# The last output item of block 2's first layer in two halves of tokens

## The edit

In layer 0 the fourth item is no longer made with 512 columns: TensorE makes the 256 columns of `x` for both banks of the pair, then those of the context for its first bank in `M[1]`, then the sums of squares, then the context's second bank in `M[2]`. VectorE adds the two `x` parts when they are made, makes the feed-forward's input with a wait for each chunk of the context's second bank, and adds the two context parts behind `shifted_h`; the last of these additions frees the pair of banks. A semaphore is renamed from `first_bank` to `part_made`. Layer 1 is as before.

```diff
# TensorE
-                for i in range(4):
+                for i in range(4 if last else 3):
                     form2_b(item + WOVEN_ITEMS[layer]["out", 0, i], split2(pos + 31 + i), ...)
+                if not last:
+                    w, it = split2(pos + 34), item + WOVEN_ITEMS[layer]["out", 0, 3]
+                    bank = start_item(it)
+                    for half in range(2):
+                        tokens = slice(T * half, T * half + T)
+                        for b in range(2):
+                            for k in range(KD):
+                                out_ = M[1 + b][:, 0:T] if half else bank[b][:, 0:T]
+                                mm = products3(out_, w, slice(k * PC + 128 * b, k * PC + 128 * b + 128),
+                                               (y2_up[:, k, tokens], y2_low[:, k, tokens]), k == 0, k == KD - 1)
+                                if (half, b) == (1, 1):
+                                    mm.then_inc(part_made if k < KD - 1 else gemm_filled, 1)
+                            if half == 0:
+                                mm.then_inc(part_made, 1)
+                            elif b == 0:
+                                seam_sums(n_norm, layer)
 ...
-                seam_sums(n_norm, layer)
                 if last:
+                    seam_sums(n_norm, layer)
# VectorE, shifted_h
                 for c in range(KD):
+                    if f.n == 2 * DEPTH and c < KD - 1:
+                        dve.wait_ge(part_made, next(parts_made))
+                    elif f.n == 2 * DEPTH:
+                        filled(dve, f.item - 1)
                     whole_part(f, c, shift, 0)
                     if c >= 2:
                         low_part(f, c - 2)
# VectorE, the four output items of a layer
+                def last_out(half, b):
+
+                    it, m = item + WOVEN_ITEMS[layer]["out", 0, 3], 6 + b
+                    return dve.scalar_tensor_tensor(out=xT[:, half, m, :], in0=M[1 + b][:, 0:T] if half else pair[it % 2][b][:, 0:T],
+                                                    scalar=modded(16)(m, half), in1=xT[:, half, m, :],
+                                                    op0=ALU.mult, op1=ALU.add)
+
                 for n in range(4):
+                    if n == 3 and not last:
+                        for b in range(2):
+                            dve.wait_ge(part_made, next(parts_made))
+                            last_out(0, b).then_inc(first_half_added, 1)
+                        continue
                     residual(item + WOVEN_ITEMS[layer]["out", 0, n], 1, halves_of(layer), modded(16), n, n == 3,
                              first_half_added)
 ...
                 f = ffn2[2 * layer]
                 shifted_h(f, n_norm, shifts[0])
+                if not last:
+                    last_out(1, 0)
+                    last_out(1, 1).then_inc(pair_free[(item + WOVEN_ITEMS[layer]["out", 0, 3]) % 2], 1)
                 n_norm += 1
```

More of the change, by code:

```diff
@@ L684, in program @@
         silu_ready, hid_whole_ready = sem("silu_ready"), sem("hid_whole_ready")
-        x_half, first_bank = sem("x_half"), sem("first_bank")
+        x_half, part_made = sem("x_half"), sem("part_made")
         sq_sum_step, r_ready, gate_scaled, glu_scaled = (sem(n) for n in (
@@ L2059, in form2_b @@
                     if by_bank and (b, k) == (0, n_k - 1):
-                        mm.then_inc(first_bank, 1)
+                        mm.then_inc(part_made, 1)
                 if part == parts - 1:
@@ L2964, in ffn @@
                         else:
-                            dve.wait_ge(first_bank, next(first_banks))
+                            dve.wait_ge(part_made, next(parts_made))
                             add_half(0, 0).then_inc(x_half, 1)
@@ L2999, in glu_gated @@
                 dve.tensor_tensor(out_ap, gl, src, ALU.mult).then_inc(pair_free[it % 2], 1)
-            first_banks = iter(range(1, 64))
+            parts_made = iter(range(1, 64))
             def residual(item, n_items, halves, gain, first=0, by_bank=False, added=None):
@@ L3582, in _ @@
                 low_of(32)
-                for n in range(4):
+                def last_out(half, b):
[3 more added lines that the diff above has]
+                                                    op0=ALU.mult, op1=ALU.add)
+                for n in range(4):
+                    if n == 3 and not last:
+                        for b in range(2):
+                            dve.wait_ge(part_made, next(parts_made))
+                            last_out(0, b).then_inc(first_half_added, 1)
+                        continue
                     residual(item + WOVEN_ITEMS[layer]["out", 0, n], 1, halves_of(layer), modded(16), n, n == 3,
```

## The program it belongs to

```python
for l in range(DEPTH):
    last = l == DEPTH - 1
    ...
    x = x + g1 * merge(br_a, br_b, br_c, gates, w_out[l])          # y @ w_out
    x = x + g2 * swiglu(modulate(rmsnorm_2(x, norm2_g[l]), sh2, sc2), w_ffn_in[l], w_ffn_out[l])
    if not last:
        ...
        xc = xc + cg1 * merge(cbr_a, cbr_b, cbr_c, gatesc, w_out[l])
        xc = xc + cg2 * swiglu(modulate(rmsnorm_2(xc, norm2_g[l]), csh2, csc2), w_ffn_in[l], w_ffn_out[l])
```

## Baseline

| what | value |
|---|---|
| time, median of 3 runs | 2611.05 us (2610.19 to 2611.32) |
| profiled execution, its own time | 2619.01 us |
| its span in the trace | 2617.2 us |
| PE busy | 2587.1 us, 99% of the span |
| DVE busy | 1979.4 us, 76% |
| ACT busy | 1266.0 us, 48% |
| PE on the chain that ended last | 89% |

### One profiled run, no edit

One profiled execution on the slowest core, in us unless ns is written; L12 is line 12 of the kernel. 1 busy time (PEld: TensorE's weight loads), 2 busy tenths in 40 slices (PEclk: granted clock), 3 DMA queues, 4 the chain that ended last, 5 costly groups with the idle time before them and its releaser, 6 DMA issues.

```text
span 2617.2 us, 38588 instructions
## 1 busy us (share of the span) xinstructions
PE 2587.1 (99%) x16110; PEld 2239.9 (86%) x16110; DVE 1979.4 (76%) x2586; ACT 1266.0 (48%) x1617; POOL 603.9 (23%) x420
## 2 busy tenths in 40 slices
PE   8999999999999999999999999999999999999998
PEld 7889779888889878988898777788888899888887
DVE  8867686997987687786998645458778779866884
ACT  5545555444444645544433544544544443665543
POOL 4311011331420010232006301124313203411430
PEclk9999999999999999999999999999999999999999
DMA  8565676667666668456233322255555534445653
GB/s 255 182 192 180 204 239 196 230 214 240 234 228 214 204 198 258 162 192 193 81 93 97 85 65 65 65 161 193 177 193 193 177 114 133 125 126 153 216 178 102
DMA packets 430308, 445.47 MB, mean 170 GB/s; under 512 B 13983, under 2 KB 417560, under 8 KB 430134
## 3 DMA queue, kind: packets, MB, share of 16 engines
q1 hardware_dynamic: 426728, 436.80, 52.1%
q0 software_dynamic: 2400, 5.40, 1.0%
q10 hardware_dynamic: 1006, 0.79, 0.1%
HBM read 441.79 MB, written 1.17 MB: 169 GB/s over the span
## 4 chain that ended last, share of the span: by engine, by line
PE 89%; DVE 4%; issue 3%; ACT 1%; DMA 1%; POOL 1%; SPq 0%; ACTq 0%; DVEq 0%; POOLq 0%
PE bank L2084 31%; PE bank L2044 24%; PE bank L2088 16%; PE bank L2037 6%; PE bank L2079 3%; PE bank L2380 1%; PE bank L2619 1%; PE bank L2610 1%; PE bank L2287 1%; DVE R L3418 1%; DMA bias_na<-rpb_scratch 1%; DVE lower L845 1%; PE bank L2477 1%; PE bank L2494 0%; DMA ring<-in_w_in 0%
## 5 line engine op out<-in xcount | busy, mean ns | idle before, releaser
L1329 ACT ACTIVATE upper<-ring 128x2048 fp32r<-128x2048 f32 (+1 forms) x237 | 441.9, 1867 | 622.6 <-PE bank L2088 615.4
L2769 DVE TENSOR_TENSOR lower<-ring,upper 128x2048 fp32r<-128x2048 f32 (+1 forms) x237 | 587.8, 2481 | 158.4 <-ACT upper L1329 158.1
L2084 PE MATMUL bank<-h_pair,upper 128*128 128x512 f32 x2464 | 606.6, 393 | 8.7 <-DVE h_pair L2823 4.6
L2084 PEld LDWEIGHTS bank<-h_pair,upper 128*128 128x128 f32 x2464 | 455.8, 189 | 100.3 <-issue 8.8
L2088 PE MATMUL bank<-h_pair,lower 128*128 128x256 f32 x2464 | 339.7, 284 | 0.0
L2044 PE MATMUL bank<-h_up,lower 128*128 128x512 f32 (+1 forms) x1280 | 337.5, 347 | 0.4 <-DVE h_low L2836 0.4
L2088 PEld LDWEIGHTS bank<-h_pair,lower 128*128 128x128 f32 x2464 | 325.3, 192 | 11.4
L2084 PE MATMUL bank<-hid_pair,upper 128*128 128x512 f32 x1232 | 297.6, 392 | 0.0
L2044 PEld LDWEIGHTS bank<-h_up,lower 128*128 128x128 f32 x1280 | 223.7, 189 | 46.8 <-issue 17.1
L2084 PEld LDWEIGHTS bank<-hid_pair,upper 128*128 128x128 f32 x1232 | 225.7, 188 | 43.2
L1075 POOL TENSOR_TENSOR A<-A 128x512 f32<-128x512 f32 x77 | 186.2, 2418 | 288.6 <-ACT A L1378 288.6
(11 more groups left out here) (394 smaller groups left out, 4337.9 us busy)
## 6 DMA issues: line engine op xcount, KB each, us to landing
ring<-in_w_ffn_in SPq DMA_DIRECT2D x153, 1024.0 KB, 5.1
ring<-in_w_ffn_out SPq DMA_DIRECT2D x56, 1024.0 KB, 5.1
ring<-in_w_mix_in SPq DMA_DIRECT2D x48, 1024.0 KB, 5.4
ring<-in_w_in SPq DMA_DIRECT2D x42, 1024.0 KB, 5.3
ring<-in_w_mod SPq DMA_DIRECT2D x32, 1024.0 KB, 5.6
ring<-in_w_ffn_out SPq DMA_DIRECT2D x28, 768.0 KB, 4.6
ring<-in_w_mix_out SPq DMA_DIRECT2D x16, 1024.0 KB, 8.0
xT<-in_w_mod SPq DMA_DIRECT2D x32, 512.0 KB, 6.0
```

What stands on the lines that cost most here:

```text
L1329: act.activation(f.upper(p)[:, 0:n], slot[:, 0:n], ACT.Copy).then_inc(up_ready, 1)
L2084: pe.matmul(bank[:, 0:2 * T], up[:, cols], x_pair.rearrange("p e t -> p (e t)"), start=first, stop=False)
L2769: dve.tensor_tensor(f.lower(p)[:, 0:n], slot[:, 0:n], f.upper(p)[:, 0:n].bitcast(F32), ALU.subtract)\
```

## Timing with the edit

About level: a run takes 0.14% more time than it did.

The changed kernel took 2614.09 us, the median of 20 runs (2610.67 to 2617.49), against 2610.74 us of the kernel before (2608.98 to 2612.52) beside it: a ratio of 1.0014, 95% interval 1.0008 to 1.0021, so 2.1 to 5.5 us longer.

The account below looks back on a forecast made before the run. TensorE was taken as the bound. The second piece coming 1.1 us later, after a 4.6 us wait that consumes the 3.6 us lead, plus 1.6 us of slow resumption gave +2.7 us: 2613.6 us, between 2608.0 and 2616.0.

Parts of the forecast that it names:

- a sum of 2.7 us: Net loss forecast at the feed-forward's start: second piece 1.1 us later, plus 1.6 us if TensorE resumes slowly.
- the work for `x` in front gives the input earlier: Before the feed-forward: normalized input begins 2.35 us earlier, the 2.30 us idle is covered, first piece starts 1.8 us earlier.
- The lead: At the end of the feed-forward's first piece: 3.6 us earlier than before, then lost at the second piece.
- 96 products of 256 columns cost little more than 48 of 512: Last output item: at 0.119 against 0.228 us per product, it grows from 10.9 to 11.4 us.
- the pair is free too late: Feed-forward's second piece: context additions behind both weight splits free its banks at 1756.2, a wait of 4.6 us.
- The clock's price: Feed-forward, after the wait: if TensorE resumes as slowly as after the 2.30 us idle, another 1.6 us go.

## Review

### Why the prediction was right, and which term was too small in the trace

The change made the kernel 3.35 us slower (2.1 to 5.5), where a sum of 2.7 us was forecast, and the cause is the forecast one. The feed-forward's second piece (the product with the second 256 columns of its weights) uses the pair of banks of the last output item. That pair was freed only by the context's additions, which VectorE made after two weight splits. TensorE, the engine that bounds the kernel, stood idle for 4.84 us there and resumed at the lower clock. With the pair freed by the second addition for `x`, the last that reads it, and the work in the order of the change, both went, and the kernel took 2608.43 us beside 2609.84 of the kernel before. With the late release alone put into the kernel before, it took 2615.66 us beside the same 2609.84.

Point by point, in durations of the traces, counted from VectorE's first addition of the third output item, which is the same in all the kernels:

- That the work for `x` in front gives the input earlier was right. The preparation began 2.3 us sooner (10.86 instead of 13.18 us behind that addition; 2.35 was forecast), the idle time of 2.30 us went, and the first piece ran in 5.64 us at a granted clock of 1.00 instead of 7.41 us at 0.74. Its end came 18.84 us behind that addition (1747.21 - 1728.37). In the run with the late release alone, which up to there is the kernel before at a clock like that of after, it came at 22.24 (1749.87 - 1727.63). The lead is 3.4 us; 3.6 was forecast.
- That 96 products of 256 columns cost little more than 48 of 512 was right: the last bank's 24 took 2.88 us, 0.120 each, as products of 256 columns in the feed-forward had taken before (0.119).
- That the pair is free too late was right, and the wait near its size: 4.84 us against 4.6. Part of the rest is that the second split's piece of weights landed later: its transfer starts when the last output item ends, and that item, which now has the sums of squares inside it, ends 13.20 us behind the addition instead of 10.85. ScalarE waited 0.54 us for the piece, VectorE 0.16 us for ScalarE.
- The clock's price was too small for the execution that was traced: 1.6 us were put in, from what the first piece had lost after an idle time of 2.30 us. After 4.84 us the 16 products took 6.59 instead of 3.65 us, 2.94 more. With added products in the wait, so that TensorE was idle for 0.31 us only, the same 16 took 3.90 us at a clock of 1.00.

Two numbers of the forecast do not follow from its own working. What the first piece had lost is 7.4 - 5.6 = 1.8 us, not 1.6, and 2.7 us on 2611.05 give 2613.75 us, not 2613.6. Neither changes what it says.

The sum by the traces is thus 4.84 - 3.4 + 2.94 = 4.4 us, inside the measured 2.1 to 5.5 but above its middle. The 2.94 us are from one execution, and the clock was not the same in all: of the 20 executions of the changed kernel the 11 with a mean granted clock of 0.998 have a median of 2613.84 us, the 9 at 0.996 or 0.997, the traced one of 2615.79 us among them, one of 2615.96. With the late release alone, after a wait of 3.44 us, the same 16 products lost 1.70 us, and with that price the sum would be 3.1. So what a typical execution pays for the clock at this place is not shown, and it can lie nearer to the forecast's 1.6 than 2.94 does. The Trainium skill, "TensorE: Matmul & The Clock Gate", section "Terms", gives the penalty as the time under the throttle multiplied by the lost share of the clock. The trace agrees nearly: 6.59 us at a mean of 0.57 lose 6.59 x 0.43 = 2.8 us, and 2.94 were measured.

What stays open is why freeing the pair early brings only 1.4 us over the kernel before (between 4.2 us gained and 0.5 us lost). The lead is 3.4 us; of it 0.52 us go into a wait of the third piece for VectorE's reads of the first piece's banks, which come behind the splits and additions, and 0.29 us into the products behind that wait (3.94 us for 16 instead of 3.65). At the end of the third piece the trace still leads that of the kernel before by 2.7 us (30.81 instead of 33.48 us behind the addition). Where the other 1.3 us go no run shows; they are within the interval.

### What to carry to other kernels

When work is moved behind other work on an engine with slack, look at what its last instruction releases: here two additions that nobody needed soon carried the signal that frees a pair of banks, and it turned a lead of 3.4 us into a loss. Give the signal to the last instruction that touches the shared buffer, not to the last of the group. And price an idle time of TensorE as the wait and the slow products behind it: here 2.94 us came on top of 4.84 in the traced execution, and 1.70 on top of 3.44 with the late release alone.

### What the runs showed of the hardware

- The slow clock came at different places after the idle times, as seen in one execution of each kernel. After 2.30 us, in the kernel before, the stretch from 1745.40 to 1748.68 us still had a granted clock of 0.95, and that from 1748.68 to 1752.06, with TensorE busy throughout, 0.50, the level of 1.2 GHz. In the changed kernel it fell within the wait of 4.84 us: TensorE still stood idle from 1751 to 1752 us, and the clock was at 0.50 there and from the first product on (1752.05 to 1756.00). After 0.52 us, in the kernel with the pair freed early, it stayed at 1.00, the level of 2.4 GHz. The slow stretch need not follow the idle time at once, so it can be taken for another trouble of the work that it hits.

```profile
1751.00:1752.00 1.00, 0.00 (x0) 0.00 (x0) 1.00 (x4) 0.96 (x1) 0.00 (x0) 0.50 1.10 348
1752.05:1756.00 3.95, 3.95 (x9) 3.14 (x10) 3.95 (x4) 0.00 (x0) 1.07 (x1) 0.50 1.10 348
```

- The feed-forward's products ran no faster at a granted clock of 1.00 than at 0.95: 16 of 512 columns took 3.65 us in the profiles of both kernels, and 16 of 256 columns 1.91. The sums of squares did: 0.87 us for the group at line 1999 instead of 0.90.
